# Which of four expert picks TensorE adds: the count now follows the routing pieces beside them

## Chip, cores and metric

One core of one Trainium2 chip. The metric is device microseconds of one execution of the kernel; the kernel before took 1622.18 us (median of three runs, 1620.14 to 1622.45).

## What is computed

The reference is a two-layer decoder trunk on 256 tokens of width 1024, in float32. Layer 0 mixes tokens with a gating MLP and retention, layer 1 with latent attention. After each mixer comes a PEER layer, and that is where the time goes: for each token 8 retrieval heads choose 16 of 16384 single-neuron experts, so 128 experts a token, and each has a row u and a row v of 1024 numbers.

```python
def peer(h, w_q, sub_keys, u_tab, v_tab):
    qry = (xt @ w_q).reshape(t, PEER_HEADS, 2, PEER_HALF)
    scores = jnp.einsum('thpd,pkd->thpk', qry, sub_keys).astype(jnp.float32)
    top_s, top_i = lax.top_k(scores, PEER_TOPK)
    ...
    experts = i1 * PEER_N_KEYS + i2
    gates = jax.nn.softmax(best_s, axis=-1).astype(h.dtype)
    def block(inp):
        xb, eb, gb = inp
        act = jax.nn.gelu(jnp.einsum('td,thkd->thk', xb, u_tab[eb]), approximate=False)
        return jnp.einsum('thk,thkd->td', gb * act, v_tab[eb])
```

Nothing of what is computed depends on which engine adds `gb * act * v`; it is a float32 sum over 128 experts either way.

## The kernel before

**Units, quads, groups.** The work is in four units: layer 0 block 0, layer 0 block 1, layer 1 block 0, layer 1 block 1 (a block is 128 tokens, one a partition). Each unit has 128 picks, one expert for every token at a time. Picks go in groups of `GROUP = 2` (64 a unit). Two groups are a quad here, four picks, and a unit has quads 0 to 31; the planner's times (`ROUTE_AT`, `LATE_TIMES`, the numbers that the stages `yield`) are in quads.

**One pick.** POOL gathers 128 rows of 2 x 1024 float32 (u and v beside each other in HBM, 8 KB a token, 1 MB a pick) into one of `ROWS = 10` slots with an indirect DMA (L462). It issues pick p only when pick p-10 has been used, and it goes through the picks in order. VectorE multiplies u with h and sums (L1445, `dots`), two picks a group; ScalarE takes the Gelu of both (L1035, `gelus`); VectorE multiplies with the gates (L1456, `pick_w`). Then v times pick_w is added in one of two ways. On TensorE: ScalarE builds a diagonal matrix (L1042, `diag`) and TensorE multiplies it with the v half into the PSUM accumulator `moe`, two 128x512 matmuls a pick (L814), four records a pick in the profile. On VectorE: one `scalar_tensor_tensor` onto x (L1426, `add_row`), issued after the dots of the next group. At the end of a unit `moe` is added to x (L1434, `add_rest`).

**Who adds which.** `te_picks_of(u, g)` says how many of a quad's four picks TensorE takes; `TE_PICKS` splits that over the quad's two groups, the larger half first. The first picks of a group are TensorE's, the others VectorE's. `TE_BEFORE` and `VE_BEFORE` count what semaphores `te_used` and `ve_used` must show before a slot is issued again (`wait_picks_done`).

**What runs beside.** While the picks of unit u go through, `interleave` puts between the groups the mixer of unit u+1 (quads 0 to 18), its first routing steps (from quad 18 or 20) and the later routing steps of unit u itself. A routing step is six pieces on VectorE (`first_of_sides` to `name_experts`: max, max_index, match_replace and compares), spread at the times of `route_times`. SP streams the weights of the products into a ring meanwhile, over the same DMA engines as the rows.

**What the change touches** is `routes_at(u, g)`, which looks at how many routing pieces fall on quad g, and the last line of `te_picks_of`; everything else follows from their numbers.

Of the kernel before, what the change touches and what calls it, by code (L numbers as in the profile page):

```python
# [17 lines left out]
UNITS = LAYERS * BLOCKS  # L18
# [39 lines left out]
def steps_of(u):  # L58

    pairs = [(h, h + 2) for h in range(0, PH, 2)]  # L60
    return [(0, 1), (1, 2)] + pairs[1:] if u == 0 else pairs
# [16 lines left out]
def route_times(u, i):  # L78


    early = EARLY_STEPS[u]
    if i < early:
        at, gap = ROUTE_AT[layer_of(u)] + 5 + 3 * i, 0.5
    else:
        at, gap = LATE_TIMES[u > 0][i - early]
    return [at + k * gap for k in range(6)] + [at + 3 * gap + 0.5, at + 6 * gap]


def routes_at(u, g):

    late = [route_times(u, i) for i in range(EARLY_STEPS[u], len(steps_of(u)))]
    early = [route_times(u + 1, i) for i in range(EARLY_STEPS[u + 1])] if u + 1 < UNITS else []
    spread = [int(t) == g for times in late + early for t in times[:6]]
    return sum(spread) > 1 or any(spread) and (u == UNITS - 1 or g % 2 == 1)


def te_picks_of(u, g):


    if u == 0 and g < 18:  # L100
        return 2 if g >= 10 or g % 2 else 3
    return 4 if routes_at(u, g) else 3


TE_PICKS = [te_picks_of(u, g // 2) // 2 if g % 2 else -(-te_picks_of(u, g // 2) // 2)
            for u in range(UNITS) for g in range(GROUPS)]
TE_BEFORE = [sum(TE_PICKS[:i]) for i in range(UNITS * GROUPS + 1)]
# [1423 lines left out]
```

## Time and profile before

| | |
|---|---|
| median of 3 runs | 1622.18 us (1620.14 to 1622.45) |
| the profiled execution: its own time | 1623.2 us |
| its span, first to last instruction | 1621.5 us |
| mean granted TensorE clock | 0.924 |
| TensorE (PE) busy | 1310.2 us, 81% |
| VectorE (DVE) busy | 1100.7 us, 68% |
| ScalarE (ACT) busy | 377.0 us, 23% |
| GpSimd (POOL) busy | 613.6 us, 38% |
| DMA | 654.41 MB, mean 404 GB/s |

The span is what the trace covers; the execution's own time is 1.7 us more. Busy shares are averages over the whole span, and stages with very different limits lie in it, so they tell which engine works much, not which one the end waits for.

### The profile page before, as it was taken

Reading aid. Unit: us, or ns where it says so; the run is one execution under the profiler, and the core shown is the slowest. Engines: PE = TensorE matmul, PEld = TensorE weight load, DVE = VectorE, ACT = ScalarE, POOL = GpSimd, SP = SyncE. Lnnn points to the kernel's source line nnn. Section 1 sums busy time; section 2 is a strip of 40 time slices with the busy share of each in tenths; the row PEclk is TensorE's granted clock in tenths of the full one; section 3 lists DMA queues with packets and bytes.
Section 4 is the critical chain, followed back from the end, with each engine's and each line's share of the span. In section 5 each row is a group of like instructions: output and inputs, shape, how many; then the busy total and the mean of one; then the engine's idle time right before and its main releaser. Section 6 shows DMA issues by size and latency. Waiting matters only on the chain. (4 is left out here: it accounts for less than half of the span.)

```text
span 1621.5 us, 11724 instructions
## 1 busy us (share of the span) xinstructions
PE 1310.2 (81%) x3236; PEld 591.9 (37%) x3236; DVE 1100.7 (68%) x2629; ACT 377.0 (23%) x978; POOL 613.6 (38%) x528
## 2 busy tenths in 40 slices
PE   8998999687896687888698696889799677777665
PEld 3454444233452243434244242445344222223222
DVE  1116965796676778668647787678658787777665
ACT  0203231211222132232123132323123221212111
POOL 1002332243344444334334444334334555444551
PEclk9999999789898797989899897999899899999888
DMA  9967999999999999999999999999999999999995
GB/s 378 422 264 292 365 421 422 421 421 421 421 420 422 421 421 421 421 419 422 421 421 420 416 415 389 421 401 413 421 422 387 421 422 421 421 422 421 422 411 219
DMA packets 91601, 654.41 MB, mean 404 GB/s; under 512 B 10432, under 2 KB 10576, under 8 KB 13712
## 3 DMA queue, kind: packets, MB, share of 16 engines
q0 software_dynamic: 74400, 538.75, 80.4%
q1 hardware_dynamic: 17136, 114.92, 17.3%
q8 instruction: 26, 0.43, 0.1%
q14 instruction: 39, 0.32, 0.0%
HBM read 652.58 MB, written 1.05 MB: 403 GB/s over the span
## 5 line engine op out<-in xcount | busy, mean ns | idle before, releaser
L814 PE MATMUL moe<-rows,diag 128*128 128x512 f32 x1652 | 850.4, 666 | 276.4 <-ACT diag L1042 276.1
L462 POOL DMA_INDIRECT rows<-in_peer_uv,experts x512 | 606.8, 1185 | 966.6 <-PE moe L814 695.0
L1445 DVE CUSTOM_DVE_ANT_0 rows<-rows,h 128x1024 f32<-128x1024 f32 x512 | 619.1, 1224 | 320.3 <-DMA rows<-in_peer_uv,experts 316.9
L814 PEld LDWEIGHTS moe<-rows,diag 128*128 128x128 f32 x1652 | 336.5, 211 | 761.4 <-issue 374.9
L1035 ACT ACTIVATE gelus<-dots 128x2 f32<-128x2 f32 x256 | 52.1, 204 | 932.3 <-DVE dots L1445 932.1
L505 PE MATMUL ring<-w_ring,work 128*128 128x512 f32 x560 | 254.0, 604 | 12.0 <-DMA w_ring<-in_hy_w_out 5.3
L1042 ACT ACTIVATE diag<-ident,pick_w 128x128 f32<-128x128 f32 x413 | 148.7, 396 | 155.9 <-DVE pick_w L1456 149.4
L505 PEld LDWEIGHTS ring<-w_ring,work 128*128 128x128 f32 x560 | 106.5, 194 | 147.2 <-issue 127.5
L1426 DVE SCALAR_TENSOR_TENSOR x<-rows,pick_w,x 128x1024 f32<-128x1024 f32 x99 | 126.8, 1281 | 0.0
L505 PE MATMUL ring<-rows,work 128*128 128x512 f32 x192 | 86.1, 605 | 2.5 <-DMA rows<-in_hy_w_in 2.5
L1456 DVE TENSOR_TENSOR pick_w<-gelus,gates 128x2 f32<-128x2 f32 x256 | 40.8, 159 | 66.8 <-issue 54.8
L505 PEld LDWEIGHTS ring<-rows,work 128*128 128x128 f32 x192 | 36.8, 194 | 47.2 <-issue 46.0
L1445 DVE DVE_READ_ACCUMULATOR2_ANT dots<- 128x1 f32 x512 | 41.7, 81 | 0.0
L1035 ACT ACT_TABLE_LOAD x29 | 37.2, 1283 | 0.5
L826 ACT ACTIVATE work<-ring 128x512 f32<-128x512 f32 (+2 forms) x53 | 29.1, 578 | 14.6 <-PE ring L489 13.7
L826 ACT ACTIVATE qry<-ring 128x512 f32<-128x512 f32 (+1 forms) x34 | 19.2, 563 | 51.9 <-PE ring L736 25.2
L1102 DVE TENSOR_TENSOR x<-ring,x 128x512 f32<-128x512 f32 x8 | 5.3, 688 | 31.4 <-PE ring L505 31.4
L1374 DVE TENSOR_TENSOR route_work<-route_work,top_f 128x512 f32<-128x512 f32 (+2 forms) x36 | 22.8, 633 | 1.2
L1377 DVE TENSOR_REDUCE side_e<-route_work 128x32 f32<-128x512 f32 (+2 forms) x36 | 22.6, 626 | 1.2
L1372 DVE TENSOR_TENSOR route_work<-side_f,iota 128x512 f32<-128x512 f32 (+2 forms) x36 | 22.7, 630 | 0.7
L1017 ACT ACT_TABLE_LOAD x16 | 20.5, 1283 | 0.3
L729 PEld LDWEIGHTS ring<-keysT,work 128*128 128x128 f32 x128 | 16.7, 191 | 9.1 <-issue 6.7
(128 smaller groups left out, 632.4 us busy)
## 6 DMA issues: line engine op xcount, KB each, us to landing
w_ring<-in_hy_w_in SPq DMA_DIRECT2D x25, 1024.0 KB, 11.8
w_ring<-in_peer_w_q SPq DMA_DIRECT2D x22, 1024.0 KB, 10.2
rows<-in_hy_w_in SPq DMA_DIRECT2D x15, 1024.0 KB, 26.0
w_ring<-in_hy_w_out SPq DMA_DIRECT2D x11, 1024.0 KB, 14.1
rows<-in_peer_uv,experts POOLq DMA_INDIRECT x512, 17.5
w_ring<-in_mla_w_out SPq DMA_DIRECT2D x8, 1024.0 KB, 11.7
rows<-in_peer_w_q SPq DMA_DIRECT2D x6, 1024.0 KB, 5.2
w_ring<-in_mla_w_down SPq DMA_DIRECT2D x8, 704.0 KB, 13.2
```

The costliest lines, as they stand in the source:

```text
L462: pool.indirect_dma_start(rows[:, slot, :], None, a["peer_uv"], bass.IndirectOffsetOnAxis(experts[:, u % 2, p:p + 1], 0)).then_inc(rows_la ...
L505: mm = nc.tensor.matmul(bank, act[:, k % KD * P:(k % KD + 1) * P], w[:, k % 4, :], start=k == first, stop=k == last, skip_group_check=True)
L814: last = nc.tensor.matmul(moe[:, c * BANK:(c + 1) * BANK], diag[:, group % 2, k, :], rows[:, slot, D + c * BANK:D + (c + 1) * BANK], start ...
L826: nc.scalar.activation(dst, bank[0:parts, 0:width], func).then_inc(evac_of(u, name), 1)
L1035: nc.scalar.activation(gelus[:, group % 2, :], dots[:, group % 2, :], ACT.Gelu).then_inc(gelus_set, 1)
L1042: nc.scalar.mul(diag[:, group % 2, k, :], ident[:], pick_w[:, group % 2, k:k + 1]).then_inc(diag_set, 1)
L1372: step_done(nc.vector.tensor_tensor(hot, side_f[:, s, 0:np_].unsqueeze(2).broadcast_to([P, np_, TOPK]), iota[:].unsqueeze(1).broadcast_to( ...
L1374: step_done(nc.vector.tensor_tensor(hot_key.rearrange("p (m k) j -> p m k j", m=n), hot.rearrange("p (m k) j -> p m k j", m=n), keys[:, :, ...
L1377: step_done(nc.vector.tensor_reduce(side_e[:, s, 0:np_], hot_key, AX, ALU.add))
L1426: nc.vector.scalar_tensor_tensor(out=part, in0=rows[:, slot, D:2 * D], scalar=pick_w[:, group % 2, k:k + 1], in1=part, op0=ALU.mult, op1=A ...
L1445: last = nc.vector.tensor_tensor_reduce(out=rows[:, slot, 0:D], in0=rows[:, slot, 0:D], in1=h[:], scale=1.0, scalar=0.0, op0=ALU.mult, op1 ...
L1456: nc.vector.tensor_tensor(pick_w[:, group % 2, :], gelus[:, group % 2, :], gates[:, u % 2, g * GROUP:(g + 1) * GROUP], ALU.mult).then_inc( ...
```

## The change

Before, `routes_at` is a yes or no: yes where two or more routing pieces fall on the quad, or where one does and either the unit is the last or the quad's number is odd. TensorE then takes four of the quad's picks, and three otherwise. Now `routes_at` is the number of pieces, and TensorE takes 2, 3 or 4 picks for 0, 1 or 2 pieces. The first 18 quads of unit 0 are under the line above and stay as they are.

```diff
@@ -91,7 +91,7 @@
     late = [route_times(u, i) for i in range(EARLY_STEPS[u], len(steps_of(u)))]
     early = [route_times(u + 1, i) for i in range(EARLY_STEPS[u + 1])] if u + 1 < UNITS else []
     spread = [int(t) == g for times in late + early for t in times[:6]]
-    return sum(spread) > 1 or any(spread) and (u == UNITS - 1 or g % 2 == 1)
+    return sum(spread)
 
 
 def te_picks_of(u, g):
@@ -99,7 +99,7 @@
 
     if u == 0 and g < 18:
         return 2 if g >= 10 or g % 2 else 3
-    return 4 if routes_at(u, g) else 3
+    return min(4, 2 + routes_at(u, g))
```

Evaluated, the two functions give TensorE these picks:

| unit | before | now | quads that differ |
|---|---|---|---|
| 0 | 86 | 76 | 19 to 22 and 26 to 31, each 3 to 2 |
| 1 | 108 | 88 | 0, 4, 5, 12, 19 to 24, 28 to 31 from 3 to 2; 7, 9, 11, 13, 15, 17 from 4 to 3 |
| 2 | 108 | 88 | as in unit 1 |
| 3 | 111 | 82 | 0, 4, 5, 12, 19 to 31 from 3 to 2; 6 to 11 and 13 to 18 from 4 to 3 |
| all | 413 | 334 | 79 picks go from TensorE to VectorE |

Two places of the order, first a middle one. On VectorE, in unit 2, quad 13 and the first group of quad 14, the program had (L1445 the dots of a pick, L1456 the pick weights, L1426 the add of a row, L1249 to L1257 the first piece of a routing step):

```order
L1445 ISA dots 128x1
L1456 TENSOR_TENSOR pick_w<-gelus,gates 128x2
L1249 MAX top_v<-qry 128x8 x4
L1252 MAX_INDEX top_i<-top_v,qry 128x8 x4
L1257 MATCH_REPLACE route_work<-top_v,qry 128x128 x4
L1445 ISA rows,dots<-rows,h 128x1024
L1445 ISA dots 128x1
L1445 ISA rows,dots<-rows,h 128x1024
L1445 ISA dots 128x1
L1456 TENSOR_TENSOR pick_w<-gelus,gates 128x2
```

and has now:

```order
L1445 ISA dots 128x1
L1456 TENSOR_TENSOR pick_w<-gelus,gates 128x2
L1249 MAX top_v<-qry 128x8 x4
L1252 MAX_INDEX top_i<-top_v,qry 128x8 x4
L1257 MATCH_REPLACE route_work<-top_v,qry 128x128 x4
L1445 ISA rows,dots<-rows,h 128x1024
L1445 ISA dots 128x1
L1445 ISA rows,dots<-rows,h 128x1024
L1445 ISA dots 128x1
L1426 SCALAR_TENSOR_TENSOR x<-rows,pick_w,x 128x1024
L1456 TENSOR_TENSOR pick_w<-gelus,gates 128x2
```

One row add has come between the dots and the pick weights of the group after the routing piece.

The other place is the end of VectorE's program, the last two groups of unit 3 (L1434 adds `moe` to x). Before:

```order
L1445 ISA rows,dots<-rows,h 128x1024
L1445 ISA dots 128x1
L1456 TENSOR_TENSOR pick_w<-gelus,gates 128x2
L1426 SCALAR_TENSOR_TENSOR x<-rows,pick_w,x 128x1024
L1434 TENSOR_TENSOR x<-moe,x 128x1024
```

Now:

```order
L1445 ISA rows,dots<-rows,h 128x1024
L1445 ISA dots 128x1
L1426 SCALAR_TENSOR_TENSOR x<-rows,pick_w,x 128x1024
L1456 TENSOR_TENSOR pick_w<-gelus,gates 128x2
L1426 SCALAR_TENSOR_TENSOR x<-rows,pick_w,x 128x1024
L1434 TENSOR_TENSOR x<-moe,x 128x1024
```

Here too one add has come between the last dots and the last pick weights: that of the second pick of the group before, which was TensorE's.

## Rows read from the trace of the kernel before

**Rows 1.** The page: DMA busy in tenths and GB/s, 40 slices of the span.
```profile
DMA  9967999999999999999999999999999999999995
GB/s 378 422 264 292 365 421 422 421 421 421 421 420 422 421 421 421 421 419 422 421 421 420 416 415 389 421 401 413 421 422 387 421 422 421 421 422 421 422 411 219
```
**Rows 2.** The page: the chain that ended last, followed back, by line.
```profile
DMA rows<-in_peer_uv,experts 6%; PE moe L814 1%; DVE x L1426 0%; POOL rows L462 0%; DVE work L1412 0%; DVE x L1434 0%; ACT diag L1042 0%; DVE work L1066 0%; DVE dots L1445 0%; DVE pick_w L1456 0%; DVE rows L1445 0%; ACT roots L853 0%; DVE rstd L1074 0%; DVEq L1455 0%; DVE sums L1066 0%
```
**Rows 3.** The page: groups that the change adds to, takes from, or leans on.
```profile
L814 PE MATMUL moe<-rows,diag 128*128 128x512 f32 x1652 | 850.4, 666 | 276.4 <-ACT diag L1042 276.1
...
L1445 DVE CUSTOM_DVE_ANT_0 rows<-rows,h 128x1024 f32<-128x1024 f32 x512 | 619.1, 1224 | 320.3 <-DMA rows<-in_peer_uv,experts 316.9
...
L1042 ACT ACTIVATE diag<-ident,pick_w 128x128 f32<-128x128 f32 x413 | 148.7, 396 | 155.9 <-DVE pick_w L1456 149.4
...
L1426 DVE SCALAR_TENSOR_TENSOR x<-rows,pick_w,x 128x1024 f32<-128x1024 f32 x99 | 126.8, 1281 | 0.0
```
**Rows 4.** Windows: the end of unit 0, units 1, 2, 3; columns in line one.
```profile
core 0: us, PE busy (x) PEld busy (x) DVE busy (x) ACT busy (x) POOL busy (x), PEclk, DMA share, GB/s
408.00:555.00 147.00, 119.22 (x284) 53.07 (x283) 95.64 (x212) 32.72 (x93) 61.48 (x51) 0.89 1.01 421
555.00:925.00 370.00, 302.17 (x798) 141.16 (x798) 263.30 (x633) 95.72 (x260) 151.57 (x129) 0.93 1.01 420
925.00:1287.00 362.00, 303.09 (x820) 143.02 (x819) 264.03 (x639) 96.95 (x261) 151.71 (x127) 0.93 1.00 410
1287.00:1609.00 322.00, 230.95 (x443) 90.13 (x442) 233.76 (x536) 63.50 (x186) 150.97 (x122) 0.90 0.99 409
```
**Rows 5.** Windows: VectorE's fullest 40 us, TensorE's fullest, and a stretch without routing.
```profile
1080.00:1120.00 40.00, 32.79 (x112) 17.44 (x111) 35.55 (x97) 15.77 (x46) 18.08 (x16) 0.91 0.98 392
1200.00:1240.00 40.00, 40.00 (x121) 19.95 (x120) 26.97 (x78) 10.65 (x29) 13.57 (x13) 1.00 0.96 385
1520.00:1580.00 60.00, 41.12 (x73) 15.74 (x72) 37.57 (x65) 9.02 (x30) 30.57 (x24) 0.84 1.01 415
```
**Rows 6.** POOL's gathers, whole span: durations, and DMA to landing.
```profile
L462 POOL DMA_INDIRECT rows<-in_peer_uv,experts x512: 932/938/1983, 131.5 to 1592.7; - x171
...
DMA to landing us min/median/max: 5.5/17.5/31.9
```
**Rows 7.** The same view, window 1080 to 1120.
```profile
DMA to landing us min/median/max: 13.0/15.0/17.3
```
**Rows 8.** The same view, window 1200 to 1240.
```profile
DMA to landing us min/median/max: 11.2/14.4/19.3
```
**Rows 9.** Timeline of VectorE inside TensorE's fullest window: dots that waited for a landing.
```profile
1219.52 1.23 DVE L1445 CUSTOM_DVE_ANT_0 rows<-rows,h 128x1024 f32<-128x1024 f32 x1 [1.26 <-DMA rows<-in_peer_uv,experts]
...
1224.49 1.23 DVE L1445 CUSTOM_DVE_ANT_0 rows<-rows,h 128x1024 f32<-128x1024 f32 x1 [1.25 <-DMA rows<-in_peer_uv,experts]
```
**Rows 10.** Timeline of the end: the last dots to `moe` added; start, duration, engine.
```profile
1607.03 7.11 PE L814 MATMUL moe<-rows,diag 128*128 128x512 f32 x12 [2.79 <-ACT diag L1042]
...
1608.95 1.22 DVE L1445 CUSTOM_DVE_ANT_0 rows<-rows,h 128x1024 f32<-128x1024 f32 x1 [1.22 <-DMA rows<-in_peer_uv,experts]
...
1610.11 0.08 DVE L1445 DVE_READ_ACCUMULATOR2_ANT dots<- 128x1 f32 x1
...
1610.51 0.16 DVE L1456 TENSOR_TENSOR pick_w<-gelus,gates 128x2 f32<-128x2 f32 x1 [0.33 <-issue]
1610.71 0.40 ACT L1042 ACTIVATE diag<-ident,pick_w 128x128 f32<-128x128 f32 x1 [0.28 <-DVE pick_w L1456]
...
1613.12 0.19 PEld L814 LDWEIGHTS moe<-rows,diag 128*128 128x128 f32 x1 [0.24 <-issue]
1614.18 1.22 DVE L1434 TENSOR_TENSOR x<-moe,x 128x1024 f32<-128x1024 f32 x1 [2.19 <-PE moe L814]
```

## The prediction, as it was made

> **What bounds the kernel now.** I read the slices first. From the sixth slice to the next to last the DMA digit is 9, and the rate is 421 or 422 GB/s in most of them, whatever the engines do [rows 1]. The chain of waits says the same from the other end: its largest part by far is the landing of gathered rows (6%), TensorE's adds are 1% [rows 2]. VectorE waits 316.9 us in all for rows, in front of its dots; TensorE's adds wait 276.1 us for ScalarE's diagonals, which wait for VectorE's pick weights, which wait for rows [rows 3]. So every engine idles behind the gathers. The windows by unit show DMA busy at 0.99 to 1.01, and no other engine above 84% (TensorE 303.09 of 362 us, VectorE 264.03 of 362) [rows 4].
>
> Two 40 us windows need a closer look, since the rate is lower there: 392 GB/s where VectorE is fullest (35.55 us) and 385 GB/s where TensorE is busy all 40 us [rows 5]. But inside the second, two dots that each began when their row landed, two picks apart, start 1219.52 and 1224.49: 4.97 us, or 2.49 a pick [rows 9]. 1 MB each 2.49 us is 1.0486 / 2.49 = 421 GB/s, the full pace. So rows arrive at full pace even where the mean share dips; the dip is not time to be won.
>
> How deep is that queue? A gather takes 17.5 us from issue to landing in the median, and 5.5 us at the least [rows 6]. At one row per 2.49 us that is 17.5 / 2.49 = 7 of the 10 slots in flight. In the two tight windows the least is 13.0 and 11.2 us [rows 7, 8]. What lies above 5.5 us is only queueing: a slot could come free 13.0 - 5.5 = 7.5 us and 11.2 - 5.5 = 5.7 us later there before the pace breaks.
>
> **The change, part by part.**
>
> *TensorE* loses 79 picks. One costs 850.4 / 413 = 2.06 us of busy time [rows 3], so 79 x 2.06 = 163 us go, from 1310 to 1147. It is not the bound, and rows come at full pace where it is fullest [rows 9]. Worth on the path: nothing.
>
> *ScalarE* loses 79 diagonals of 0.396 us, 31 us [rows 3]. Hidden; it is busy 23% of the span.
>
> *VectorE* gains 79 adds of 1.281 us [rows 3]: 101.2 us, from 1100.7 to 1202. By stretch [rows 4]: end of unit 0, 10 adds, 12.8 us onto 95.64 of 147 (to 74%); unit 1, 20 adds, 25.6 onto 263.30 of 370 (78%); unit 2, 25.6 onto 264.03 of 362 (80%); unit 3, 29 adds, 37.1 onto 233.76 of 322 (84%). The cover is the wait for rows. Per quad without routing, 9.95 us of landings now face 4 dots and 2 adds, 4 x 1.30 + 2 x 1.28 + 2 x 0.16 = 8.1 us. The rows at 1520 to 1580 agree: 37.57 us in 60 now [rows 5], 6 quads, so 6 adds more, 45.3 of 60. If the cover were gone, 101 us would be the price.
>
> *The tightest place* is 1080 to 1120, quads 13 to 16 of unit 2. VectorE has 4.45 us idle there [rows 5]; quads 13 and 15 bring two adds, 2.56 us. It fits, with the add of quad 12 (1.28) carried in. Behind an add on VectorE stand the pick weights of the next group, behind those the diagonals and then the slots. In quads 9 to 18 of units 1 and 2 six adds are new (9, 11, 12, 13, 15, 17); were not one absorbed by idle time, slots would come free 6 x 1.28 = 7.7 us later at the end of it, against the 5.7 to 7.5 us of queue. I expect most absorbed, and 0 us.
>
> *When slots come free.* A pick moved to VectorE is released after the next group's dots instead of after its diagonal and four records. The next group lands 2 x 2.49 us later, then dots and add, 1.3 + 1.28, so 7.6 us after landing. Through TensorE it takes the dots, Gelu, weights and diagonal (some 2.2 us, from 1608.95 to 1611.11 in the last group) and up to 12 records in 7.11 us [rows 10], so 4.6 to 9.3. Within 3 us of each other, far inside the queue's depth. 0 us.
>
> *POOL* issues as many gathers. Its issue takes 938 ns in the median and 1983 at most [rows 6]; what draws the long ones out is not in this row, and VectorE's wide instructions may be it. Bound from above: all 79 adds stretch one issue by 1.045 us, 83 us of POOL time, still below 2.49 us for each row. From below: none. 0 us on the path. The Trainium skill, page "SBUF — State Buffer", section "SBUF: two separate sides", states that a VectorE instruction with two SBUF inputs and a GpSimd one that reads SBUF exclude each other for the whole instruction; by that rule each add could hold one issue for its 1.281 us, against this change. By the row it costs nothing, as 1983 ns is under the pace.
>
> *The end.* After the last dots (read out at 1610.11) VectorE now adds a row before the last pick weights, 1.28 us. Those start near 1611.39 instead of 1610.51: 0.9 us later [rows 3, 10]. The diagonal then ends near 1611.99 instead of 1611.11. TensorE was still on the group before; its last weight load was at 1613.12 and the add of `moe` began at 1614.18. Now it has nothing queued, and its four records begin at once. Weight loads there are 0.43 us apart (0.19 + 0.24): the last at 1612.03 + 3 x 0.43 = 1613.32, 0.2 us later than before. At the halved clock (0.86 apart, 1614.61, and 0.43 more for the record) it is 1.9 us later. The rest of the tail is the same. Between 0.2 and 1.9 I take 0.8: a mean of 0.84 of two levels, 1 and 0.5 [rows 5], is a clock that is full about two thirds of the time, and 0.2 + 1.7 / 3 = 0.8.
>
> **Sum.** Rows and weights are the same bytes at the same pace: 0. Tail +0.8. 1623.2 + 0.8 = 1624.0 us against the profiled execution. That one is 1.0 us above the median of the runs, so I say 1623.0 us. A measurement here can tell about 0.2%, 3.2 us; this is no change.
>
> **The rivals.**
>
> *VectorE starves the queue (slower).* The six new adds of quads 9 to 18 pile up without idle time between, in units 1 and 2 both. For: 35.55 of 40 us is full already, and one wait there for ScalarE can eat the 4.45. Against: the queue holds 5.7 us more. It decides once the delay passes that. Price: 7.7 - 5.7 = 2.0 us in each of two units, 4.0, so 1622.2 + 0.8 + 4.0 = 1627. If no queue helped, 2 x 7.7 = 15 us, 1638. Chance 0.09.
>
> *TensorE's fullness did cost (faster).* In 1200 to 1240 the share is 0.96, and 0.98 in 1080 to 1120 [rows 5], against 1.01: 2.0 + 1.2 us; unit 3 has 0.99 over 322 us [rows 4], 6.4 us at most. With fewer adds on TensorE slots there come free sooner. If all of the first two and some of the third came back, 5 us: 1618. Against: the rows' own pace [rows 9]. Chance 0.06.
>
> *TensorE's clock falls.* TensorE now takes 2 of 4 picks where it took 3, and PEclk is 0.84 in the stretch without routing, 1.00 where TensorE is full [rows 5]. At 1.2 GHz for all adds without routing a pick's four records take 3.4 instead of 1.7 us; slots come 1.7 us later, hidden, and the end is 1.9 us later: 1624. Within the bound. Chance 0.10. The Trainium skill, page "TensorE: Matmul & The Clock Gate", section "HAM oscillation", warns that a matmul loop with waits between bursts falls back to half clock each time; it speaks against a change that thins the bursts, and would give the 1624 here.
>
> *The change does not do what it says.* Only if the table did not move: it gives 334 picks, and the program shows them. Chance 0.
>
> **The numbers.** Forecast 0.75, clock 0.10, VectorE 0.09, gain 0.06. Nearly all of the first two lies within 0.2%, so same 0.85; slower 0.09; faster 0.06. The range takes in the first two with their bounds (tail 0.2 to 1.9, runs from 1620) and reaches toward the gain, to 1619, and to the first price of the VectorE rival, 1627.
>
> **What would show it.** After the change: L814 with 334 x 4 = 1336 records, L1426 178, L1042 334; VectorE near 1200 us busy with 101 us less waiting for rows; TensorE near 1150, less where its clock is full, more at the half. DMA share 1.00 in the windows of units 1 to 3, issue to landing still 15 us or more in the median, and 11 or more at the least in the tight window. The end: the last pick weights 1.3 us after the last readout (0.4 before), and the add of `moe` 5.2 to 7 us after the last row landed (5.2 before). It is wrong if gathers land less than 6 us after their issue in any stretch past unit 0's start, or if dots follow one another more than 2.5 us apart without weights between.

## The result, and the profile after

The change takes 1624.7 us (median of 18 runs, 1622.17 to 1626.49), the kernel before 1621.18 us (18 runs, 1619.38 to 1626.02) beside it. The ratio is 1.0019, 95% interval [1.0012, 1.0025]: 1.9 to 4.1 us slower. That is on the edge of the 0.2% that I had named as the least that can be told, so "no change" held by little, and the interval does leave out zero. It also leaves out the rise of 0.8 us that I had forecast. The profiled execution took 1624.63 us, span 1622.9.

The page after: busy time, the slices that answer to [rows 1], the DMA queues, and the groups that answer to [rows 3].

```profile
PE 1232.4 (76%) x2920; PEld 542.3 (33%) x2920; DVE 1187.0 (73%) x2708; ACT 353.7 (22%) x899; POOL 631.7 (39%) x528
...
DMA  9967999999999999999999999999999999999995
...
q14 instruction: 41, 0.34, 0.1%
...
L814 PE MATMUL moe<-rows,diag 128*128 128x512 f32 x1336 | 760.6, 718 | 338.5 <-ACT diag L1042 338.4
...
L1445 DVE CUSTOM_DVE_ANT_0 rows<-rows,h 128x1024 f32<-128x1024 f32 x512 | 618.9, 1224 | 264.9 <-DMA rows<-in_peer_uv,experts 261.6
...
L1426 DVE SCALAR_TENSOR_TENSOR x<-rows,pick_w,x 128x1024 f32<-128x1024 f32 x178 | 228.2, 1282 | 0.0
```

VectorE has its 79 adds and waits less for rows (261.6 us against 316.9). TensorE has 316 records fewer, and each is longer, 718 ns against 666, since the granted clock fell from 0.924 to 0.873. DMA is as full as before.

The windows that answer to [rows 4] and [rows 5], columns as there:

```profile
555.00:925.00 370.00, 279.74 (x716) 128.68 (x716) 283.61 (x651) 89.32 (x238) 157.32 (x128) 0.88 1.01 417
925.00:1287.00 362.00, 283.50 (x741) 130.12 (x740) 286.60 (x661) 91.37 (x241) 150.63 (x128) 0.87 1.01 414
1287.00:1610.00 323.00, 207.42 (x327) 73.95 (x328) 265.69 (x565) 55.41 (x158) 158.91 (x122) 0.79 0.98 407
```

```profile
1080.00:1120.00 40.00, 28.42 (x96) 14.61 (x95) 37.85 (x97) 13.97 (x40) 16.36 (x14) 0.80 0.96 383
```

VectorE is at 37.85 of 40 us in its fullest window (35.55 + 2.56 = 38.1 was the sum). The gathers of that window, in the view of [rows 7], still take at least 10.9 us to land, far above the 5.5 of an empty queue:

```profile
DMA to landing us min/median/max: 10.9/13.7/16.4
```

That holds elsewhere too: from 408 to 1600 us no gather landed less than 10.9 us after its issue (11.2 before). So the queue never ran dry. Yet the last row landed at 1610.57 instead of 1608.93, and both traces are level (408.06 and 408.24 us) where row 77 lands, just before the first quad that differs. From there to the last landing it took 1202.5 us instead of 1200.7. What made rows late is seen in the timeline of VectorE, at its dots that waited for a landing, where nothing but rows is loaded:

```profile
1519.32 1.23 DVE L1445 CUSTOM_DVE_ANT_0 rows<-rows,h 128x1024 f32<-128x1024 f32 x1 [1.25 <-DMA rows<-in_peer_uv,experts]
...
1524.28 1.23 DVE L1445 CUSTOM_DVE_ANT_0 rows<-rows,h 128x1024 f32<-128x1024 f32 x1 [1.25 <-DMA rows<-in_peer_uv,experts]
...
1530.23 1.22 DVE L1445 CUSTOM_DVE_ANT_0 rows<-rows,h 128x1024 f32<-128x1024 f32 x1 [2.23 <-DMA rows<-in_peer_uv,experts]
...
1535.20 1.23 DVE L1445 CUSTOM_DVE_ANT_0 rows<-rows,h 128x1024 f32<-128x1024 f32 x1 [1.25 <-DMA rows<-in_peer_uv,experts]
```

Two picks take 4.96 or 4.97 us, but once 5.95: the row of 1530.20 landed 3.46 us after the one ahead of it, not 2.49. Such gaps, 3.40 to 3.49 us between landings, come here and there, 15 from row 77 on before and 18 after, most of them (14 and 15) within 2 us of a packet of DMA queue 14, which carries instructions (the page shows 39 packets, 0.32 MB, before and 41, 0.34 MB, after). VectorE's program is the one that got longer: 3124 records in the trace, its waits included, then 3282. The two counts prove nothing by themselves: the runs below without the large dose on VectorE, whose traces have every landing, show 12 to 19 such gaps, in no order of their programs' length. They gave the theory to test.

### The profile page after: what moved, and what is told of

It is laid out like the page before. It is cut to its first block and busy times, and to the rows that moved or that the text cites. A ratio compares the mean times of both kernels' runs of the same rounds, so it can differ in the third digit from the quotient of the medians.

```text
span 1622.9 us, 11171 instructions
## 1 busy us (share of the span) xinstructions
PE 1232.4 (76%) x2920; PEld 542.3 (33%) x2920; DVE 1187.0 (73%) x2708; ACT 353.7 (22%) x899; POOL 631.7 (39%) x528
## 5 line engine op out<-in xcount | busy, mean ns | idle before, releaser
L814 PE MATMUL moe<-rows,diag 128*128 128x512 f32 x1336 | 760.6, 718 | 338.5 <-ACT diag L1042 338.4
L462 POOL DMA_INDIRECT rows<-in_peer_uv,experts x512 | 624.9, 1220 | 948.8 <-PE moe L814 626.5
L1445 DVE CUSTOM_DVE_ANT_0 rows<-rows,h 128x1024 f32<-128x1024 f32 x512 | 618.9, 1224 | 264.9 <-DMA rows<-in_peer_uv,experts 261.6
L814 PEld LDWEIGHTS moe<-rows,diag 128*128 128x128 f32 x1336 | 281.5, 222 | 788.0 <-ACT diag L1042 483.0
L505 PE MATMUL ring<-w_ring,work 128*128 128x512 f32 x560 | 260.7, 616 | 23.3 <-DMA w_ring<-in_hy_w_in 8.5
L1426 DVE SCALAR_TENSOR_TENSOR x<-rows,pick_w,x 128x1024 f32<-128x1024 f32 x178 | 228.2, 1282 | 0.0
L1042 ACT ACTIVATE diag<-ident,pick_w 128x128 f32<-128x128 f32 x334 | 125.6, 398 | 214.5 <-DVE pick_w L1456 209.5
L1456 DVE TENSOR_TENSOR pick_w<-gelus,gates 128x2 f32<-128x2 f32 x256 | 40.7, 159 | 39.4 <-issue 26.8
L1445 DVE DVE_READ_ACCUMULATOR2_ANT dots<- 128x1 f32 x512 | 42.2, 82 | 0.0
## 6 DMA issues: line engine op xcount, KB each, us to landing
w_ring<-in_mla_w_down SPq DMA_DIRECT2D x8, 704.0 KB, 12.6
```

What stands on the lines that cost most here:

```text
L462: pool.indirect_dma_start(rows[:, slot, :], None, a["peer_uv"], bass.IndirectOffsetOnAxis(experts[:, u % 2, p:p + 1], 0)).then_inc(rows_la ...
L505: mm = nc.tensor.matmul(bank, act[:, k % KD * P:(k % KD + 1) * P], w[:, k % 4, :], start=k == first, stop=k == last, skip_group_check=True)
L814: last = nc.tensor.matmul(moe[:, c * BANK:(c + 1) * BANK], diag[:, group % 2, k, :], rows[:, slot, D + c * BANK:D + (c + 1) * BANK], start ...
L1042: nc.scalar.mul(diag[:, group % 2, k, :], ident[:], pick_w[:, group % 2, k:k + 1]).then_inc(diag_set, 1)
L1426: nc.vector.scalar_tensor_tensor(out=part, in0=rows[:, slot, D:2 * D], scalar=pick_w[:, group % 2, k:k + 1], in1=part, op0=ALU.mult, op1=A ...
L1445: last = nc.vector.tensor_tensor_reduce(out=rows[:, slot, 0:D], in0=rows[:, slot, 0:D], in1=h[:], scale=1.0, scalar=0.0, op0=ALU.mult, op1 ...
```

## The experiments

All ratios are to the kernel before, run beside each. The rows' times come from one profiled execution a kernel, and that need not be a typical one: run 2's was the slowest of its eleven, 3.4 us above their median, run 7's the fastest, 3.2 us below. The rivals were A (VectorE's longer program is fetched in more packets, and each holds the rows up 0.95 us), B (VectorE's added work) and C (the thinner TensorE at its lower clock), later D (the extra instructions cost by their own time).

**1. TensorE without the 79 picks, nobody adds them.** The table of the change; in `add_row` and `wait_picks_done`:

```diff
-                for n, k in enumerate(range(TE_PICKS[group], GROUP)):
+                for n, k in enumerate(range(OLD[group], GROUP)):
...
+            elif k < OLD[group]:
+                eng.wait_ge(dots_set, group + 1)
```

> TensorE, ScalarE and the split of the picks are those of the change, but the 79 picks that it gives to VectorE are added by nobody (so the output lacks them) and their slots come free right after the dots. VectorE's program is as long as before. Theory A, instruction fetch (in both traces the rows' landings, 2.49 us apart, have a gap of 3.4 us at most of the 8192-byte packets of DMA queue 14; 15 such gaps before from 408 us on, 18 after, 0.95 us each; VectorE's longer program means more of them): no loss, 1621 us. Theory B, VectorE's added 101 us of work delays the slots or POOL: no loss either, 1621 us. Theory C, a thinner TensorE at the lower clock (0.873 against 0.924) costs: the loss stays, 1624 to 1625 us.

1622.11 us, ratio 1.0 [0.9991, 1.0009]. Rows took 1200.1 us from 408 us on, with the clock at 0.877. C falls as the cause of late rows: a thin TensorE alone does not slow them.

**2. The new adds one column wide.**

```diff
+                    m = 1 if k < OLD[group] else D
-                    nc.vector.scalar_tensor_tensor(out=part, in0=rows[:, slot, D:2 * D], ...
+                    nc.vector.scalar_tensor_tensor(out=part[:, 0:m], in0=rows[:, slot, D:D + m], ...
```

> The change, but each of VectorE's 79 new adds takes one column instead of 1024 (the output lacks the rest). Same instructions, same waits, same order; 79 x 1.2 = 95 us less VectorE work. Theory A: the loss of the longer program stays, 158 instructions / 128 a packet x 0.95 = +1.2 us, 1622 to 1623. Theory B: no loss, 1621. Theory C: the whole loss, 1624 to 1625.

1623.62 us, 1.0009 [1.0, 1.0018]; rows 1202.3 us, as in the whole change. The loss of the rows is there with next to none of the added work. The time lies 1.6 us below the change's beside intervals that overlap; up to 1.2 us of that can be the end, where the add ahead of the last pick weights is gone too.

**3. The new adds on top of the kernel before.**

```diff
-TE_PICKS = NEW
+TE_PICKS = OLD
...
+                    if k < OLD[group]:
+                        half = part.rearrange("p (a n) -> p a n", a=2)
+                        v = decay[:].rearrange("p r n -> p (r n)").unsqueeze(1).broadcast_to([P, 2, 4 * P])
```

> The kernel before with all its picks on TensorE, and 79 further adds of 1024 columns on VectorE where the change has them (of a constant tile onto x, so the output is off by them). Theory A: +1.2 us, 1622 to 1623. Theory B: the whole loss, 1624 to 1625, or what of it is not the slots' release. Theory C: no loss, 1621.

1623.29 us, 1.001 [1.0001, 1.0019]; rows 1202.6 us. The same loss again, with TensorE as before. By time alone A and B cannot be told apart here, with run 2 it speaks for A.

**4 and 5. Waits that do no work, two doses,** on VectorE in the kernel before:

```diff
                 last.then_inc(dots_set, 1)
+                if u and routes_at(u, g // 2) == 0:
+                    for _ in range(8):
+                        dve.wait_ge(x_landed[0], 16)
```

> The kernel before with eight more waits on a long met semaphore behind the dots of every pick in the quads without routing of units 1 to 3: 45 x 4 x 8 = 1440 instructions of 64 bytes on VectorE's queue, no engine work, no more dependence. Theory A: 1440 / 128 = 11 more packets, 11 more gaps of 0.95 us: +10.7 us, 1632, and some 11 more gaps of 3.4 us between landings. Theories B and C: VectorE is idle 25% there, so 1621 to 1622.

1624.33 us, 1.0019 [1.001, 1.0028]. The 10.7 us did not come, since the dose was 360 instructions and not 1440 (the page's count went from 11724 to 12084). So the second dose was range(32):

> The first dose was smaller than I wrote: the eight waits stood behind a group, not a pick, and go two to an instruction, so it was 360 instructions (VectorE's records 3124 to 3484), 2.8 packets; by theory A 2.7 us, and 3.1 came. Now 32 waits a group in the same quads: 45 x 2 x 16 = 1440 instructions, 11.2 packets of 8192 bytes on queue 14. Theory A: +10.7 us, 1632, and 11 or so more gaps of 3.4 us. Theory D, VectorE's extra instructions cost by their own time or by late slots, not by the packets: 32 waits take 1.6 us a group (49 ns an instruction was seen twice a pick), in groups where VectorE waits 1.2 us a row for landings: 0 to 2 us, 1621 to 1624.

1633.6 us, 1.0079 [1.0065, 1.0092], +12.8 us. Rows took 1214.2 us, 13.5 more, and 27 gaps stood where 15 had. The page of this run:

```profile
span 1631.9 us, 13164 instructions
...
q14 instruction: 52, 0.42, 0.1%
```

and its dots around two gaps of 3.4 us (L1455 is L1445 before), in a stretch that has rows alone on the DMA:

```profile
1507.79 1.23 DVE L1455 CUSTOM_DVE_ANT_0 rows<-rows,h 128x1024 f32<-128x1024 f32 x1 [0.29 <-DMA rows<-in_peer_uv,experts]
1511.22 1.23 DVE L1455 CUSTOM_DVE_ANT_0 rows<-rows,h 128x1024 f32<-128x1024 f32 x1 [2.20 <-DMA rows<-in_peer_uv,experts]
...
1536.10 1.23 DVE L1455 CUSTOM_DVE_ANT_0 rows<-rows,h 128x1024 f32<-128x1024 f32 x1 [0.41 <-DMA rows<-in_peer_uv,experts]
1539.55 1.23 DVE L1455 CUSTOM_DVE_ANT_0 rows<-rows,h 128x1024 f32<-128x1024 f32 x1 [1.59 <-DMA rows<-in_peer_uv,experts]
```

The idle time in brackets is that before the dots: VectorE stood waiting for a row that came late. Nor had the late rows been asked for late: each of the 27 that ended such a gap had been issued at least 15.2 us before it landed. So D falls. The instructions did not make VectorE late; they made the row late. The slope is 12.8 / 1440 = 8.9 ns an instruction; the interval allows 7.3 to 10.4, and 11.2 packets of 0.95 us would be 7.4.

**6 and 7. Fewer instructions,** in the kernel before and in the change:

```diff
-                dve.wait_ge(pick_w_set, group + 1)
                 for n, k in enumerate(range(TE_PICKS[group], GROUP)):
+                    if n == 0:
+                        dve.wait_ge(pick_w_set, group + 1)
...
-                    if VE_BEFORE[group] + n:
+                    if n:
                         dve.wait_ge(ve_used, VE_BEFORE[group] + n)
...
-                if group >= 2:
-                    dve.wait_ge(diag_set, TE_BEFORE[group - 1])
```

> The kernel before without waits that others imply: diag_set before the pick weights (the Gelu of the group comes behind those diagonals on ScalarE), ve_used before a group's first add and pick_w_set where a group has no add. Some 355 EVENT_SEMAPHORE instructions fewer on VectorE, 2.8 packets. Theory A: -2.6 us, 1618.7, 2 to 3 gaps fewer. Theory D: these instructions run while VectorE multiplies or waits, so nothing, 1621.

> The same in the changed kernel: some 434 instructions fewer than the change, 276 fewer than before. Theory A: -3.2 us against the change, 1621.4 or below; against the kernel before -2.0, 1619.3, if the packets are the whole loss, and 1621 if 1.9 us of it have another cause. Theory D: 1624.5, as the change.

By the page they have 350 instructions less (11724 to 11374) and 429 less (11171 to 10742). 1619.37 us, 0.9988 [0.9979, 0.9997], and 1621.09 us, 0.9997 [0.9988, 1.0006]. The first is the fastest kernel of this study and its interval lies below 1, by little: about 2 us. The second is 0.0022 below the change's ratio, 3.6 us where A gave 3.2, and so level with the kernel before. But its fair counterpart is the first, which was run beside it: against that the change still costs 0.0009, 1.5 us, with intervals that overlap. I had written ahead of it 1619.3 if the packets are the whole loss, and 1621 if 1.9 us of it have another cause; 1621.09 speaks for the second. Rows took 1198.8 and 1198.9 us, the latter in that fastest execution.

**8. The end as before.** In `te_picks_of` of the change:

```diff
+    if u == UNITS - 1 and g >= 28:
+        return 3
```

> The change, but the last four quads of unit 3 keep three picks on TensorE. My prediction had its whole loss, 0.8 us, at the end; the trace shows the tail from the last landing to the last instruction 12.5 before and 12.3 after. If the end costs: 1 to 2 us less than the change, 1623. If it does not: 1624.5, as the change.

1623.15 us, 1.0008 [0.9999, 1.0017]: between the two, and its interval meets that of the change. It leans to the end having a share, but its one trace does not show it: the end took 12.3 us, as in the change's first trace.

**9 and 10. The large dose on other engines,** the same lines with `act.` behind the Gelu, and with `pe.` ahead of the matmuls.

> The kernel before with the 32 waits a group of the last dose on ScalarE's program instead of VectorE's, in the same 90 groups: 1440 instructions, 11 packets of queue 14. If any packet of that queue holds the rows up: +11 to 12 us, 1633, as on VectorE. If it is VectorE's own fetches that do it: ScalarE is busy 23% and waits for dots, so 1621 to 1622.

> The same 1440 instructions on TensorE's program: 5.6 packets of 16384 bytes on queue 8, whose packets stand beside no gap in the two traces. If only queue 14 holds the rows up: 1621 to 1623. If bytes of instructions count wherever they go: +11 us, 1632.

1621.95 us, 1.0002 [0.9993, 1.0011], and 1621.51 us, 1.0003 [0.9994, 1.0012]. ScalarE's dose brought 11 packets onto queue 14 as well (the first page below), TensorE's 5 onto queue 8 (the second), and the rows took 1200.2 and 1199.9 us.

```profile
q14 instruction: 50, 0.41, 0.1%
```

```profile
q8 instruction: 31, 0.51, 0.1%
```

So it is not the queue and not the bytes. Of the three engines tried, only VectorE's instructions cost. The single packets say the same. While rows land, from row 77 on, the trace of before has 30 packets on queue 14, of which 16 have a gap of 3.40 to 3.49 us within 2 us. With the dose on VectorE it is 22 of 41, with the dose on ScalarE 14 of 41. Packets with nothing but landings at full pace around them are 4 before, 4 with VectorE's dose and 13 with ScalarE's: its packets passed without holding a row up.

**11. More work, not one instruction more:** in the kernel before, the second dots of the 79 groups over 2048 columns.

```diff
+                    if k == GROUP - 1 and NEW[group] < OLD[group]:
+                        m, hh = 2 * D, rows[:, slot, 0:2 * D]
```

> The kernel before, in which the second dots of the 79 groups where the change has a new add read and write 2048 columns instead of 1024 (u and v by themselves, so the output is off): 79 x 1.1 = 85 us more VectorE work without one instruction more. Theory A: 1621, rows from 408 us on in 1200.7 as before. Theory B, VectorE's work has a share in the loss: 1622 to 1623.

1622.23 us, 1.0003 [0.9994, 1.0011]; rows 1199.3 us. VectorE was busy 1181.2 us, 80.5 more than before, and it was hidden behind the gathers, as the prediction had it. B falls as the cause of late rows and of the whole loss; a share in the time of up to 1.8 us lies within the interval.

**12. The change once more.**

> The change once more beside these three, so that its size stands on the same chip and hour: the 158 instructions are 1.2 packets and explain 1.2 to 1.4 us by both doses. If that is all, 1622.6; if the 3.1 us of the first comparison hold, 1624.5, and 1.7 us are left to the work of the adds.

1625.18 us, 1.0019 [1.001, 1.0028]. The size holds, and it is more than the 1.2 to 1.4 us that the packets explain. This execution shows a second part that the first one did not have. The end in the profile of the first, in the view of [rows 10]:

```profile
1613.58 1.98 PE L814 MATMUL moe<-rows,diag 128*128 128x512 f32 x4 [2.12 <-ACT diag L1042]
```

```profile
1615.60 1.23 DVE L1434 TENSOR_TENSOR x<-moe,x 128x1024 f32<-128x1024 f32 x1 [1.19 <-PE moe L814]
```

and of the second:

```profile
1613.74 3.77 PE L814 MATMUL moe<-rows,diag 128*128 128x512 f32 x4 [2.12 <-ACT diag L1042]
```

```profile
1617.56 1.23 DVE L1434 TENSOR_TENSOR x<-moe,x 128x1024 f32<-128x1024 f32 x1 [2.98 <-PE moe L814]
```

The same four records took 1.98 us in one and 3.77 in the other: nearly all at 2.4 GHz, and at 1.2. The granted clock over the end, from 1610 us on, was 0.82 (to 1616) and 0.54 (to 1618). From the last landing to the last instruction it is 12.3 us in the first and 14.1 in the second. Before it was 12.5.

**Together.** "Records" are those of VectorE with its waits, "rows" the time from the landing of row 77 to that of the last, "tail" from there to the last instruction:

| kernel | records | packets of queue 14 | rows, us | tail, us | ratio |
|---|---|---|---|---|---|
| fewer, before | 2774 | 37 | 1198.8 | 12.5 | 0.9988 |
| fewer, after | 2853 | 37 | 1198.9 | 12.3 | 0.9997 |
| before | 3124 | 39 | 1200.7 | 12.5 | 1 |
| picks out | 3124 | 39 | 1200.1 | 12.2 | 1.0 |
| wide dots | 3124 | 39 | 1199.3 | 13.6 | 1.0003 |
| waits on TensorE | 3124 | 39 | 1199.9 | 12.6 | 1.0003 |
| waits on ScalarE | 3124 | 50 | 1200.2 | 12.4 | 1.0002 |
| change, end as before | 3274 | 41 | 1201.5 | 12.3 | 1.0008 |
| change | 3282 | 41 | 1202.5 | 12.3 | 1.0019 |
| change again | 3282 | 41 | 1202.1 | 14.1 | 1.0019 |
| adds of one column | 3282 | 41 | 1202.3 | 13.1 | 1.0009 |
| adds twice | 3282 | 41 | 1202.6 | 12.3 | 1.001 |
| waits, 8 | 3484 | 42 | 1202.4 | 13.6 | 1.0019 |
| waits, 32 | 4564 | 52 | 1214.2 | 13.0 | 1.0079 |

The rows go by VectorE's records, whatever these do, though not along a line: the five traces with 3124 records lie between 1199.3 and 1200.7 us, mean 1200.0, the four with 3282 between 1202.1 and 1202.6, mean 1202.4, and 202 records more add nothing to that. So one trace is good to about 1 us, and the rows of the change are some 2.3 us longer by these means, 1.4 to 1.8 by the trace of before alone.

## Why the prediction came out as it did

The time lay within the range, 1.7 us above the forecast, and the class was right. That was partly luck: the forecast rise was 0.8 us, all of it in the tail, the measured one 1.9 to 4.1, and 1.4 us or more of it came by a path that I had put at nothing. The steps:

*Rows set the time, and the other engines have room.* Right. 79 picks off TensorE (run 1) and 80.5 us onto VectorE (run 11) each left the time where it was; the queue stayed above 10 us in VectorE's fullest window.

*"Rows and weights are the same bytes at the same pace: 0."* This step failed. The bytes were the same, the pace was not. The change adds 158 instructions to VectorE's program (an add and mostly one wait each), at 8.9 ns by the dose of run 5 some 1.4 us; the rows of the traces took 1.4 to 1.8 us more than in the trace of before, 2.3 by the means. What lies between 1.4 and 2.3 is not explained. I had counted what each add does and not that it must be fetched. The trace of before had shown it: gaps of 3.4 us in a row of 2.49.

*The tail, +0.8 between 0.2 and 1.9.* The two traces of the change give -0.2 and +1.6. The pick weights came 1.2 us after the readout instead of 0.4, as worked out; at the full clock the last weight load then came 0.2 us sooner after the landing than before, where I had 0.2 later. The clock at the end decides, and at which level it stands differs from one execution to the next. My 0.8 was a mean of the two cases that I had worked out; run 8 leans the same way, without being clear of the noise.

*Sum.* Rows, 1.4 to 2.3, and tail, somewhere between -0.2 and 1.6, make 1.2 to 3.9 us against the measured 1.9 to 4.1. They overlap; how often the end is slow was not measured, and a small share of the adds' own work was not excluded, so the share of each stays open. That the packets are not the whole is what runs 6 and 7 say against each other.

*TensorE -163 us.* Mis-sized: 78 us. At the lower clock a pick costs 760.6 / 334 = 2.28 us busy instead of 2.06, and the products beside it took longer too. The rival of the falling clock was right that the clock falls (0.924 to 0.873), that a slower TensorE leaves the rows alone (run 1) and that the end can come late by it. Its 1624 came near by luck: it had the whole rise at the end, and the first trace, whose end was not late at all, took 1624.63 us through its rows.

*VectorE +101 us.* It was 86; records overlap a little. The wait for rows fell by 55 us, not 101; the wait before the pick weights and other idle time gave the rest.

*The rival of the starved queue* did not come, and *the gain* did not come: rows took no less time with a thinner TensorE than before.

*What I named as proof of error,* dots more than 2.5 us apart without weights between, was a poor test: those gaps were in the trace before as well.

## What to carry to other kernels

Where one resource is full from end to end, ask of a change not only what it does for the busy engines but what it puts on that resource. Here the gathers' pace depended on the number of VectorE's instructions, waits among them. Taking out waits that others imply (350 and 429 instructions by the page) made the kernel before 2.0 us and the change 3.6 us faster, about as much as giving 79 picks to VectorE had cost. And look at the pace itself, landing by landing: a mean share of 1.00 hid 15 gaps of 0.95 us.

## What the hardware showed that I had not expected

Each gap was 0.95 us longer than the pace. 1440 further instructions that do nothing cost 12.8 us on VectorE, 8.9 ns each, and 0.3 and 0.5 us, within noise, on ScalarE and TensorE. That VectorE's fetches hold up row landings is read from the doses on three engines and from the packets beside the gaps; why only VectorE's do, of the three, was not found, and the trace here does not tell which DMA engine a packet went through.

TensorE's clock at the end of the same program was at its full level in one execution and at the half in another, which alone moved the end by 1.8 us.
